# Query weights through three buffers and a ring of 13 gathered rows in a two-layer diffusion backbone

## The diff under test

The ring of gathered rows gets 13 slots. The tile of query weights shrinks from eight heads to three, and the weights of every unit are loaded anew into the buffer of unit number modulo three, once the projection that last read that buffer is done. The queue of SP issues these loads: the first three at the start of the stage, and the others ahead of the store of each tile, up to five units into the tile after it. The two tiles take the same space in SBUF together as before.

```diff
-SLOTS = 8
+SLOTS = 13
+WQ_SLOTS = 3
...
-        wq, keys = sb("pe_wq", [P, PH * KD * 2 * P]), sb("pe_keys", [P, HC * NKEYS])
+        wq, keys = sb("pe_wq", [P, WQ_SLOTS, KD * 2 * P]), sb("pe_keys", [P, HC * NKEYS])
...
-        wq_in, keys_in = [k.sem(f"pe_wq_in{head}") for head in range(PH)], k.sem("pe_keys_in")
+        wq_in, keys_in = [k.sem(f"pe_wq_in{s}") for s in range(WQ_SLOTS)], k.sem("pe_keys_in")
...
-            for head in range(PH):
-                at = slice(head * KD * 2 * P, (head + 1) * KD * 2 * P)
-                sp.dma_start(wq[:, at], ins["peer_q_w"][layer][:, at]).then_inc(wq_in[head], 16)
-                if head == 0:
+            def load_wq(u):
+                head = u % PH
+                if u >= WQ_SLOTS:
+                    sp.wait_ge(projected, u - WQ_SLOTS + 1)
+                sp.dma_start(wq[:, u % WQ_SLOTS, :], ins["peer_q_w"][layer][:, head * KD * 2 * P:(head + 1) * KD * 2 * P]).then_inc(
+                    wq_in[u % WQ_SLOTS], 16)
+
+            for u in range(WQ_SLOTS):
+                load_wq(u)
+                if u == 0:
                     sp.dma_start(keys[:], ins["peer_keys"][layer]).then_inc(keys_in, 16)
...
             for t in range(tiles):
+                for u in range(t * PH + (WQ_SLOTS if t == 0 else 5), min(U, (t + 1) * PH + 5)):
+                    load_wq(u)
                 if final:
...
             def project(u):
                 t, head = u // PH, u % PH
-                if u < PH:
-                    pe.wait_ge(wq_in[head], 16)
+                pe.wait_ge(wq_in[u % WQ_SLOTS], 16 * (u // WQ_SLOTS + 1))
...
                 for kt in range(KD):
-                    at = head * (KD * 2 * P) + kt * 2 * P
-                    mm = nc.tensor.matmul(k.ps[:, 0, 0:2 * P], hT[:, t % 2, kt, :], wq[:, at:at + 2 * P],
+                    mm = nc.tensor.matmul(k.ps[:, 0, 0:2 * P], hT[:, t % 2, kt, :], wq[:, u % WQ_SLOTS, kt * 2 * P:(kt + 1) * 2 * P],
                                           start=kt == 0, stop=kt == KD - 1)
```

## What the kernel has to compute

```python
def peer_ffn(h, w_q, sub_keys, u_tab, v_tab):
    q = (h @ w_q).reshape(bsz, length, PEER_HEADS, 2, PEER_DKEY // 2)
    s = jnp.einsum('blhcd,hcnd->blhcn', q, sub_keys)
    s_top, i_top = lax.top_k(s, PEER_TOPK)
    ...
    best_s, best_pos = lax.top_k(cand_s, PEER_TOPK)
    best_i = jnp.take_along_axis(cand_i, best_pos, axis=-1)
    gate = jax.nn.softmax(best_s, axis=-1)
    ...
    def expert_block(args):
        hb, ib, gb = args
        act = jax.nn.gelu(jnp.einsum('btd,bted->bte', hb, u_tab[ib]), approximate=False)
        return jnp.einsum('bte,bted->btd', gb * act, v_tab[ib])
```

## Baseline

| | before |
|---|---|
| median of the runs | 4958.59 us |
| lowest and highest | 4956.16 and 4961.01 us |
| profiled execution, its own time | 4953.23 us |
| span of that execution | 4951.5 us |
| PE busy | 4247.2 us (86%) |
| DVE busy | 2835.5 us (57%) |
| ACT busy | 1873.2 us (38%) |
| POOL busy | 1596.3 us (32%) |
| moved by DMA | 1515.00 MB |
| read from HBM, written | 1495.20 MB, 16.88 MB |
| gathers of expert rows | 1280, issued from 1096.6 to 4921.0 us of the span |
| issue of a load of `pe_wq` to its landing | 18.8 us, 16 loads of 1024 KB |

### Its profile

One profiled execution on the slowest core, in us unless ns is written; L12 is line 12 of the kernel. 1 busy time (PEld: TensorE's weight loads), 2 busy tenths in 40 slices (PEclk: granted clock), 3 DMA queues, 4 the chain that ended last, 5 costly groups with the idle time before them and its releaser, 6 DMA issues. The chain is left out here.

```text
span 4951.5 us, 44233 instructions
## 1 busy us (share of the span) xinstructions
PE 4247.2 (86%) x13470; PEld 2075.0 (42%) x13470; DVE 2835.5 (57%) x6696; ACT 1873.2 (38%) x5308; POOL 1596.3 (32%) x1414
## 2 busy tenths in 40 slices
PE   5999899978888888888888886999868888888887
PEld 3665366433433334333343332446533333333332
DVE  2331298236666666666666664206456666666665
ACT  1110265014444444444444443105234444444443
POOL 0000175004444444444444442000034444444443
PEclk8999899989999999999999998999989999999999
DMA  4542000449999999999999997200199999999998
GB/s 192 192 175 100 24 1 1 161 167 420 420 420 419 418 419 414 415 409 419 417 411 419 416 414 319 79 28 2 68 378 419 420 420 418 415 413 418 414 415 349
DMA packets 218686, 1515.00 MB, mean 306 GB/s; under 512 B 25464, under 2 KB 26424, under 8 KB 47824
## 3 DMA queue, kind: packets, MB, share of 16 engines
q0 software_dynamic: 184320, 1342.26, 65.7%
q1 hardware_dynamic: 34128, 169.91, 8.9%
HBM read 1495.20 MB, written 16.88 MB: 305 GB/s over the span
## 5 line engine op out<-in xcount | busy, mean ns | idle before, releaser
L1069 PE MATMUL ps<-pe_ring,pe_diag 128*128 128x512 f32 x5120 | 2489.2, 623 | 489.2 <-ACT pe_diag L1137 481.3
L1024 POOL DMA_INDIRECT pe_ring<-in_peer_uv,pe_ids x1280 | 1388.7, 1085 | 2677.2 <-PE ps L1069 1744.1
L1279 DVE CUSTOM_DVE_ANT_0 pe_ring<-pe_ring,pe_h 128x1024 f32<-128x1024 f32 x1280 | 1568.5, 1225 | 1077.8 <-DMA pe_ring<-in_peer_uv,pe_ids 1077.7
L1069 PEld LDWEIGHTS ps<-pe_ring,pe_diag 128*128 128x128 f32 x5120 | 926.1, 194 | 1898.0 <-ACT pe_diag L1137 1077.0
L1129 ACT ACTIVATE pe_act<-pe_dot 128x1 f32<-128x1 f32 x1280 | 259.5, 203 | 1708.1 <-DVE pe_dot L1279 1706.2
L1137 ACT ACTIVATE pe_diag<-ident,pe_weight 128x128 f32<-128x128 f32 x1280 | 513.8, 401 | 41.9
L1133 ACT ACTIVATE pe_weight<-pe_act,pe_gates 128x1 f32<-128x1 f32 x1280 | 377.3, 295 | 46.6 <-ACT pe_act L1129 0.4
L1039 PE MATMUL ps<-pe_wq,pe_hT 128*128 128x256 f32 x1280 | 293.2, 383 | 1.6 <-ACT pe_hT L1154 1.6
L1039 PEld LDWEIGHTS ps<-pe_wq,pe_hT 128*128 128x128 f32 x1280 | 245.3, 192 | 67.8 <-issue 37.7
L371 PE MATMUL ps<-y 128*128 128x512 f32 (+1 forms) x768 | 256.1, 492 | 6.9 <-DMA y<-in_w_xbc 6.9
L371 PEld LDWEIGHTS ps<-y 128*128 128x128 f32 x768 | 145.6, 192 | 113.2 <-issue 97.0
(11 more groups left out here) (211 smaller groups left out, 3754.3 us busy)
## 6 DMA issues: line engine op xcount, KB each, us to landing
ip_wz<-in_ada_w SPq DMA_DIRECT2D x20, 2048.0 KB, 8.1
pe_ring<-in_peer_uv,pe_ids POOLq DMA_INDIRECT x1280, 15.4
pe_wq<-in_peer_q_w SPq DMA_DIRECT2D x16, 1024.0 KB, 18.8
y<-in_w_xbc SPq DMA_DIRECT2D x24, 512.0 KB, 5.0
ada_w<-in_ada_w SPq DMA_DIRECT2D x4, 2048.0 KB, 13.6
ip_wz<-in_w_z SPq DMA_DIRECT2D x4, 2048.0 KB, 7.8
so_w<-in_ssd_out_w SPq DMA_DIRECT2D x4, 2048.0 KB, 18.5
ap_w<-in_w_qk SPq DMA_DIRECT2D x16, 512.0 KB, 3.4
```

The costliest lines, as they stand in the source:

```text
L1024: pool.indirect_dma_start(out=ring[:, n % SLOTS, :], out_offset=None, in_=ins[f"peer_uv{layer}"], in_offset=bass.IndirectOffsetOnAxis(ap=i ...
L1069: mm = nc.tensor.matmul(k.ps[:, 3 + 2 * (t % 2) + b, :], diag[:, n % NDIAG, :], ring[:, n % SLOTS, D + b * BANK:D + (b + 1) * BANK], start ...
L1279: V.tensor_tensor_reduce(out=ring[:, n % SLOTS, 0:D], in0=ring[:, n % SLOTS, 0:D], in1=h[:, t % 2, :], scale=1.0, scalar=0.0, op0=ALU.mult ...
```

## Timing with the edit

New time over old: 1.0341, so slower.

| | before | after |
|---|---|---|
| median of the runs | 4958.59 us | 5127.98 us |
| lowest and highest | 4956.16, 4961.01 us | 5122.32, 5133.64 us |
| profiled execution, its own time | 4953.23 us | 5133.64 us |
| span of that execution | 4951.5 us | 5131.9 us |

The change makes the kernel slower: the ratio is 1.0341, 95% interval 1.032 to 1.0361. That is 169 us by the medians.

A forecast was written before the change was run, and what follows sets the result against it. The prediction took the DMA engines to bound both expert stages and summed 4958.6 + 168 (added loads) + 15 (loads now among the gathers) - 10 (deeper ring) = 5132 us, between 5100 and 5165.

The forecast's parts named there:

- The bound: Both expert stages: DMA engines are the limit, busy share 1.01 at 414 to 420 GB/s, with PE busy 86%.
- The added bytes: Both expert stages: 64 added loads, 67.1 MB, cost 161 to 174 us, taken as 168, plus 15 for loads among gathers.
- The ring: Gathers of both expert stages: five more slots mostly lengthen the queue and win under 1%, taken as 10 us.
- No wait for weights: Projections in the expert stages: buffers are refilled three units, some 120 us, ahead of use, so PE does not wait.
- The strongest other way: Expert stages: weights fill gaps hidden by share 1.01, half the traffic costs nothing; near 5040 us, within 2%, chance 0.05.

## Review

### Why the prediction was right, and which of its sizes were off

The prediction was 5132 us, between 5100 and 5165. The main cause of the loss is the added DMA traffic on engines that were already full. The change loads the query weights 80 times in place of 16, 1.05 MB each. With the later loads left out (later units then use the weights of the first three heads) and the ring of 13 kept, the kernel took 4952.9 us, level with before (ratio 1.0000, 0.9991 to 1.001); with the loads and the ring put back to eight it took 5133.8 us. The change as a whole took 5127.98 us against 4958.59. The mechanism was right, and two terms of the sum were mis-sized.

- **The bound.** The prediction said that the DMA engines bound both expert stages, because their busy share was 1.01 with PE at 86%. That held: after the change the share is still 1.01, and PE, DVE and ACT do about 5% less in the same time. The Trainium skill, "DMA: Bandwidth & Descriptors", section "Issuing engines are not separate DMA queues", says that DMAs started from different engines end up interleaved on the same 16. The trace agrees: the gathers of POOL fell from 99.9% to 94.5% of the engines' time as the queue with the loads of SP rose from 1.0% to 6.7%.
- **The added bytes.** The prediction took 168 us for 64 more loads, between 161 us by the rate and 174 us by the time per byte of the hardware queue, and another 15 us for loads that no longer fit ahead of the gathers. Both together, 183 us, are too much: the two stages grew by 167.5 us. 68 loads now run among the gathers, and 68 times 1.05 MB at 420 GB/s is 170 us. The time per byte of the hardware queue over the whole run, 2.6 us per MB, was the wrong price: in the middle of the first stage the loads added 38.3 MB to that queue and 5.7 points of 1600 us, which is 2.4. Why the queue is dearer elsewhere was not looked into. Only two loads a stage, not three, moved from the free room into the gathers: the first three go at once and the next three as soon as the first projections are done, by the first gather, six of the eight of before.
- **The ring.** The prediction allowed 10 us of gain for filling the last per cent of the DMA rate. It failed. The rate did rise, from 414 to 420 GB/s to a level 420, and 13 slots against eight gained 1.8 us of stage time, both with the loads (3507.2 against 3509.0 us) and without them (3336.8 against 3338.6 us). The mean rate over 16 engines is not what a gather waits for: at the end of the stage, with 13 slots, about two of the sixteen engines were still moving data for 10 us while the others were done, and DVE still received one slot per 2.5 us. By this reading the deeper ring only lets the other engines run ahead of those two. The Trainium skill, the same page, section "Latency and other measured facts", calls engines 7 and 15 usually slower than the others in traces and offers contention for the ports that serve the descriptor rings as a best guess. A tail two engines wide agrees with that number of them; which engines they are, and why they are behind, no run here shows. In the tail they are no slower than the rest: they move 26 GB/s each, a sixteenth of 420.
- **No wait for weights.** The prediction expected the buffers to be filled more than a unit ahead. That held: no projection waited for a load, and with the same 80 loads and waits but an eighth of the later loads' bytes the two stages lost only 23.7 us, of which their bytes account for 21 to 23.
- **The strongest other way.** It was that the loads would fill gaps that the share of 1.01 hid, so that half of them cost nothing. They cost in full, 2.5 us each (170.4 us of stage time with either ring). That fits gaps on the engines that run ahead only, which a load spread over all sixteen cannot use; this is argued from the tail and not measured.

That the sum came so close is in part luck. The terms erred in opposite directions: plus 183 and minus 10 us were forecast, and in the length of the stages the loads cost 169.3 us (with the ring of eight) and the ring gave 1.8. The errors of 14 and 8 us partly cancel, and the sum of 173 us stands 5.5 us from the measured 167.5.

### What to carry to other kernels

Where the DMA share is 1.0 across a loop, space in SBUF that keeps data from being loaded again is worth its bytes divided by the rate, and a deeper ring for the loop's own transfers is worth next to nothing: here 8 slots against 13 made 2 us. Price an added load by its bytes over the rate of the full stretch, counting only the loads that fall inside it, and test it by shrinking the bytes while the orders and waits stay. Judge a ring's depth by the pace of whole transfers at their consumer, not by the mean GB/s, since the two part ways when a few DMA engines lag.

### What the runs showed of the hardware

The sixteen DMA engines do not finish a long stream of gathers together. In the 1940 us of gathering of the first stage about two fell behind by 10 to 15 us, under 1%, seen in full only once the ring was deep enough: busy share 0.13 and 0.11 in the two middle stretches of the tail, where with eight slots it fell from 0.78 straight to 0.07. Two causes stay open. The two may lose time to something that is slower for them; in the tail, though, they move 26 GB/s each, as much as the mean of a full stretch. Or they carry other traffic besides: the two queues that the profile calls instruction moved 0.44 and 0.40 MB in 1600 us, 17 and 15 us of one engine at that rate. No view here says on which engines those bytes lay.

The times of every kernel here lie, with one or two in between, in two groups about 10 us apart, before (4952 to 4953 and 4958 to 4965 us in nineteen runs) as well as after (5122 and 5134). In the profiled run after the change, 10 of the 10.8 us are lost in the projections of the state-space stage. Two stretches of 21 us there, in the kernel before:

```profile
370.00:391.00 21.00, 20.51 (x64) 11.78 (x62) 8.63 (x10) 2.06 (x4) 1.86 (x3) 1.00 0.16 55
391.00:412.00 21.00, 20.53 (x119) 15.20 (x120) 5.74 (x6) 2.60 (x5) 2.65 (x4) 1.00 0.44 185
```

The same two in the kernel after:

```profile
370.00:391.00 21.00, 21.00 (x76) 12.23 (x72) 9.34 (x11) 1.61 (x3) 2.64 (x3) 1.00 0.15 44
391.00:412.00 21.00, 20.04 (x100) 18.97 (x99) 5.74 (x6) 2.46 (x4) 2.64 (x4) 0.59 0.43 183
```

PE had been busy for practically all of the 21 us before in both, at the full clock of 2.4 GHz (1.00), and in one run it then fell to the level of 1.2 GHz for most of a stretch (mean 0.59): the matmuls with 64 columns there took 421 ns at the median in place of 275 ns. All six profiled executions fit: the two of the later group, both with the full loads, at 5133.64 and 5133.15 us, have the 421 ns and reach the first expert stage at 1075.8 and 1074.1 us; the four of the earlier group have 275 ns and reach it at 1064.0 to 1066.7 us. What sets it off, these traces do not show, and the runs without a profile cannot be looked into. It moves 7 to 12 us in code that is the same in all kernels, which is why small differences were read from the length of the stages and not from the medians.
